# A decoder trunk with 32 experts per layer: weights by whole matrices instead of quarters of four experts

### Which function is being tuned?

```python
def grouped_experts(xt, e_idx, gate, w_gate, w_up, w_down):
    ...
    def expert_block(args):
        xb, e = args
        hb = jax.nn.silu(xb @ w_gate[e]) * (xb @ w_up[e])     # (., 1024) @ (1024, 512), twice
        return hb @ w_down[e]                                 # (., 512) @ (512, 1024)
    ...
    return jax.ops.segment_sum(y_sorted * w_sorted[:, None], sorted_tok, num_segments=n_tok)

def reference(x, ...):
    h = x
    for layer in range(2):
        h = h + mixer(layer, rmsnorm(h, ...))                 # GLA, then FoX
        h = h + hier_moe(rmsnorm(h, ffn_norm[layer]), ...)
    return rmsnorm(h, final_norm)
```

### Which lines change?

A piece in a round is now one whole matrix of one expert: four pieces of gate, four of up, four of down. Each partition receives one run of 16 KB (8 rows of gate or up, 4 rows of down) where it received four runs of 4 KB. The first round of each layer keeps the quarters, and so does down of its last round. The slots of gate, up and down of a whole round are released each when the last matmul of all four pieces has run, where each piece had its own release. So that a partition's rows of down are contiguous, hidden column 4p+f is now turned to partition p, in all rounds. The code path for overflowing experts is altered too; in these executions it does not run. The diff, cut:

```diff
+            def part_of_four(layer, e, k):
                 if k < 8:
                     ...
-                return expert_w_down[layer].rearrange("e (c p) d -> p e c d", p=P)[
-                    :, bass.ds(e, n), f, :]
+                return expert_w_down[layer].rearrange("e (p c) d -> p e c d", c=FC)[
+                    :, bass.ds(e, JB), k - 8, :]
+
+            def whole_matrix(layer, e, which):
+                w = (expert_w_gate, expert_w_up, expert_w_down)[which][layer]
+                return w.rearrange("e (p c) n -> p e (c n)", c=(DC, DC, FC)[which])[:, bass.ds(e, 1), :]
...
+            def expert_piece(ph, rd, k, held=None):
+                dst, arrived, _ = ph.home(rd, k)
+                if rd.split_down if k >= 8 else rd.split:
+                    sp.dma_start(dst.rearrange("p (j n) -> p j n", j=JB),
+                                 part_of_four(ph.layer, rd.times(JB), k)).then_inc(arrived, 16)
+                else:
+                    e = held[k % JB] if ph.overflow else rd.times(JB, k % JB)
+                    sp.dma_start(dst.unsqueeze(1), whole_matrix(ph.layer, e, k // JB)).then_inc(arrived, 16)
...
+            def await_left(ph, rd, k):
+                last = ph.number(rd, 1)
+                if k < 8 and rd.split and k < 6:
+                    sp.wait_ge(ph.quarters_used, 6 * ph.layer + k + 1)
+                elif k >= 8 and rd.split_down and k < PIECES - 1:
+                    n = 3 if rd.split else 6
+                    sp.wait_ge(ph.fourths_used, 6 * ph.layer + n - 3 + k - 7)
+                elif k >= 8:
+                    sp.wait_ge(ph.y_full, at_round(last, 2, 0))
+                elif k == 6 if rd.split else k < JB:
+                    sp.wait_ge(ph.gate_full, last)
+                else:
+                    sp.wait_ge(ph.up_full, last)
...
-                with sp.Fori(1, ph.n_iter) as it:
-                    for k in range(span):
-                        sp.wait_ge(ph.pieces_used, ph.used(span * it + k - RING + 1))
-                        expert_piece(ph, it, k)
+                def whole(rd):
+                    for k in range(PIECES):
+                        if k < RING:
+                            await_left(ph, Round(rd.it, rd.off - 1), k + JB)
+                        else:
+                            await_left(ph, rd, k - RING)
+                        expert_piece(ph, rd, k)
...
+                def whole_gate_or_up(rd, r, a):
+                    ws = []
+                    for j in range(JB):
+                        home, arrived, value = ph.home(rd, JB * a + j)
+                        pe.wait_ge(arrived, value)
+                        ws.append(home.rearrange("p (c f) -> p c f", c=DC))
+                    for c in range(DC):
+                        if a == 0 and c % 4 == 0:
+                            pe.wait_ge(ph.xg_ready, at_round(r, 2, c // 4 + 1))
+                        for j in range(JB):
+                            mm = pe.matmul(PS[quarter(j), a, :], xgT[:, c, quarter(j)], ws[j][:, c, :],
+                                           start=(c == 0), stop=(c == DC - 1))
+                    mm.then_inc((ph.gate_full, ph.up_full)[a], 1)
...
-                            mm = pe.transpose(PS[:, 6, f * P:(f + 1) * P], hid[:, f * P:(f + 1) * P], ident[:])
+                    hid4 = hid.rearrange("p (q f) -> p f q", f=FC)
+                    for f in range(FC):
+                        mm = pe.transpose(PS[:, 6, f * P:(f + 1) * P], hid4[:, f, :], ident[:])
```

More of the change, by code:

```diff
@@ L320, in freed, with __init__, times @@
             ins.then_inc(bank_free[JOBS[name][0]], 1)
+        class Round:
+            def __init__(self, it, off, split=False, split_down=False):
+                self.it, self.off, self.split, self.split_down = it, off, split, split or split_down
+                self.first = isinstance(it, int) and 2 * it + off == 0
+            def times(self, per, n=0):
+                return 2 * per * self.it + per * self.off + n
         class Phase:
-            def __init__(self, tag, n_iter, layer, base, overflow):
-                self.tag, self.n_iter, self.layer, self.base, self.overflow = tag, n_iter, layer, base, overflow
+            def __init__(self, tag, layer, base, overflow):
+                self.tag, self.layer, self.base, self.overflow = tag, layer, base, overflow
                 self.sel_ready = sem(f"{tag}_sel_ready")
@@ L336, in __init__ @@
                 self.hidT_ready = sem(f"{tag}_hidT_ready")
-                self.y_left_full = sem(f"{tag}_y_left_full")
+                self.gate_full = sem(f"{tag}_gate_full")
+                self.up_full = sem(f"{tag}_up_full")
+                self.y_full = sem(f"{tag}_y_full")
                 self.y_ready = sem(f"{tag}_y_ready")
@@ L340, in __init__ @@
                 self.h_added = sem(f"{tag}_h_added")
-                self.pieces_used = sem(f"{tag}_pieces_used")
+                self.quarters_used = sem(f"{tag}_quarters_used")
+                self.fourths_used = sem(f"{tag}_fourths_used")
+                self.n_rounds = EXTRA // JB if overflow else ROUNDS
                 self.before = 0 if overflow else layer * ROUNDS
@@ L345, in __init__ @@
                 self.col0 = NE if overflow else 0
-            def home(self, it, k):
-                if self.overflow:
[L350 to L370, removed]
+            def home(self, rd, k):
+                if rd.first and k in ANNEX and not self.overflow:
+                    return annex[k - ANNEX[0]], annex_landed[k - ANNEX[0]], 16 * (self.layer + 1)
+                fill = PIECES * rd.off + k
+                if not self.overflow:
+                    fill += self.base - (0 if rd.first and k < ANNEX[0] else len(ANNEX))
+                return ring[:, fill % RING, :], self.landed[fill % RING], 16 * (3 * rd.it + fill // RING + 1)
@@ new lines, in rounds @@
+            def rounds(self, eng, body):
+                if self.overflow:
+                    with eng.Fori(0, self.n_rounds // UNROLL) as it:
+                        for u in range(UNROLL):
+                            body(Round(it, u))
+                    return
+                body(Round(0, 0, split=True))
+                with eng.Fori(0, self.n_rounds // UNROLL - 1) as it:
+                    for u in range(UNROLL):
+                        body(Round(it, 1 + u))
+                body(Round(self.n_rounds // UNROLL - 1, 1, split_down=True))
@@ L372, in trunk, with number @@
+            def number(self, rd, n=0):
+                return rd.times(1, n + self.before + START)
+        main = [Phase("moe", l, MOE_BASE[l], False) for l in range(2)]
+        over = [Phase(f"ovf{l}", l, 0, True) for l in range(2)]
         QUARTERS = 2 * TC
@@ L398, in await_used @@
                     return
-                l = 0 if i < FOX_BASE else 1
-                n = i - MOE_BASE[l]
-                sp.wait_ge(main[l].pieces_used, main[l].used(n + 1 if n < ANNEX[0] else n + 1 + len(ANNEX)))
+                await_left(main[0], Round(ROUNDS // UNROLL - 1, 1, split_down=True), PIECES + i - FOX_BASE)
             def cols(i, w, n0):
@@ L411, in rows @@
                       w.rearrange(f"({order}) n -> p c n", p=P)[:, c0:c0 + 4, :])
[L413 to L420, removed]
-                else:
-                    sp.dma_start(dst, expert_source(ph.layer, JB * r, JB, k12)).then_inc(arrived, 16)
@@ new lines, in part_of_four @@
+            def part_of_four(layer, e, k):
+                if k < 8:
+                    w = expert_w_gate if k % 2 == 0 else expert_w_up
+                    cc = k // 2
+                    return w[layer].rearrange("e (p c) f -> p e (c f)", c=DC)[
+                        :, bass.ds(e, JB), 2 * cc * FF:2 * (cc + 1) * FF]
+                return expert_w_down[layer].rearrange("e (p c) d -> p e c d", c=FC)[
[3 more added lines that the diff above has]
+                return w.rearrange("e (p c) n -> p e (c n)", c=(DC, DC, FC)[which])[:, bass.ds(e, 1), :]
@@ L446, in experts @@
-                with sp.Fori(1, ph.n_iter) as it:
-                    for k in range(span):
-                        sp.wait_ge(ph.pieces_used, ph.used(span * it + k - RING + 1))
-                        expert_piece(ph, it, k)
+                first, last = Round(0, 0, split=True), Round(ROUNDS // UNROLL - 1, 1, split_down=True)
+                for k in range(PIECES):
+                    if k not in ANNEX:
+                        n = k if k < ANNEX[0] else k - len(ANNEX)
+                        if n < RING:
+                            await_used(ph.base + n - RING)
+                        else:
+                            await_left(ph, first, n - RING)
+                    elif l == 0:
+                        await_evacuated(sp, *[f"g_o{hh}" for hh in range(GH)])
+                    else:
+                        await_full(sp, f"f_s{FH - 2}", f"f_s{FH - 1}")
+                    expert_piece(ph, first, k)
@@ new lines, in whole @@
+                def whole(rd):
```

(190 more changed lines are left out.)

48 lines of the change are left out of this document (removed).

### What does the profiler show before the change?

The page is one execution under the profiler, slowest core; times in us unless marked ns, Lnnn a source line. Parts: engine busy times, 40 slices in busy tenths (PEclk is TensorE's granted clock), DMA queues, the critical chain, the costliest instruction groups (busy, mean ns, idle before and its releaser), DMA issues.

```text
span 1274.9 us, 13481 instructions
## 1 busy us (share of the span) xinstructions
PE 956.9 (75%) x5555; PEld 453.1 (36%) x5555; DVE 194.0 (15%) x511; ACT 168.7 (13%) x350; POOL 79.7 (6%) x143
## 2 busy tenths in 40 slices
PE   7999996757575757575899999987766666665754
PEld 6655542313131313131576874531222222131311
DVE  2042311101010101010301252410101011010102
ACT  1343210100000000000310162200010001001002
POOL 1000085000000000000000000550000000000000
PEclk9999999888898989898999999996878888888978
DMA  9844679999999999999983425599999999999996
GB/s 348 302 191 154 242 314 409 409 409 409 409 409 409 410 410 410 410 409 409 388 301 133 159 105 198 212 409 409 409 410 409 410 410 409 409 410 410 410 409 247
DMA packets 126945, 444.23 MB, mean 348 GB/s; under 512 B 11545, under 2 KB 11553, under 8 KB 126898
## 3 DMA queue, kind: packets, MB, share of 16 engines
q1 hardware_dynamic: 126386, 443.56, 88.6%
q10 hardware_dynamic: 512, 0.02, 0.0%
HBM read 442.50 MB, written 1.05 MB: 348 GB/s over the span
## 4 chain that ended last, share of the span: by engine, by line
DMA 51%; PE 35%; SPq 10%; DVE 2%; issue 1%; ACT 1%; DVEq 0%; ACTq 0%
DMA ring<-in_expert_w_up_dram 26%; DMA ring<-in_expert_w_down_dram 24%; SPq L422 10%; PE ps L654 9%; PE ps L666 7%; PE ps L832 5%; PE ps L678 4%; PE ps L851 4%; PE ps L814 1%; PE ps L860 1%; PE ps L785 1%; PE ps L633 1%; PE ps L933 1%; PE ps L626 0%; PE ps L917 0%
## 5 line engine op out<-in xcount | busy, mean ns | idle before, releaser
L832 PE MATMUL ps<-ring,area 128*32 128x512 f32 x1984 | 286.7, 716 | 169.4 <-DMA ring<-in_expert_w_up_dram 96.9
L851 PE MATMUL ps<-ring,area 128*32 128x512 f32 x1024 | 156.6, 744 | 88.9 <-DMA ring<-in_expert_w_down_dram 82.4
L832 PEld LDWEIGHTS ps<-ring,area 128*32 128x32 f32 x1984 | 62.0, 122 | 379.2 <-issue 162.3
L851 PEld LDWEIGHTS ps<-ring,area 128*32 128x32 f32 x1024 | 32.2, 125 | 183.4 <-DMA ring<-in_expert_w_down_dram 102.5
L1440 DVE TENSOR_TENSOR h<-h,ps 128x512 f32<-128x512 f32 x64 | 44.0, 688 | 323.0 <-PE ps L860 323.0
L654 PE MATMUL ps<-xT,ring 128*128 128x256 f32 x384 | 83.5, 379 | 0.0
L1435 DVE TENSOR_TENSOR area<-area,ps 128x512 f32<-128x512 f32 x16 | 11.0, 688 | 455.5 <-PE ps L832 428.1
L814 PE MATMUL ps<-area,xn 128*128 128x128 f32 x512 | 62.9, 283 | 19.6 <-DVE area L1413 17.8
L654 PEld LDWEIGHTS ps<-xT,ring 128*128 128x128 f32 x384 | 72.9, 190 | 10.3 <-issue 0.5
L814 PEld LDWEIGHTS ps<-area,xn 128*128 128x128 f32 x512 | 60.0, 196 | 31.3 <-DVE h L1440 25.1
L626 PEld LDWEIGHTS ps<-ident 128*128 128x128 f32 x424 | 53.1, 205 | 29.4 <-issue 29.4
(11 more groups left out here) (231 smaller groups left out, 679.2 us busy)
## 6 DMA issues: line engine op xcount, KB each, us to landing
ring<-in_expert_w_down_dram SPq DMA_DIRECT2D x64, 2048.0 KB, 23.8
ring<-in_expert_w_gate_dram SPq DMA_DIRECT2D x62, 2048.0 KB, 23.8
ring<-in_expert_w_up_dram SPq DMA_DIRECT2D x62, 2048.0 KB, 23.7
ring<-in_gla_w_in_dram SPq DMA_DIRECT2D x6, 2048.0 KB, 18.7
ring<-in_kv_w_dram SPq DMA_DIRECT2D x4, 2048.0 KB, 21.0
ring<-in_fox_w_in_dram SPq DMA_DIRECT2D x4, 2048.0 KB, 19.9
ring<-in_gla_w_out_dram SPq DMA_DIRECT2D x2, 2048.0 KB, 11.3
area<-in_expert_w_gate_dram SPq DMA_DIRECT2D x2, 2048.0 KB, 9.6
```

Of the source, the lines that this page charges most:

```text
L832: mm = pe.matmul(PS[js, k % 2, :], xgT[:, c, js], w[:, j, c2, :], start=(c == 0), stop=(c == DC - 1))
L851: mm = pe.matmul(PS[js, 2 + half, :], hidT[:, f, js], w[:, j, half * HALF:(half + 1) * HALF], start=(f == 0), stop=(f == FC - 1))
```

### What were the times without the change?

| what | value |
| --- | --- |
| time, median of three runs | 1277.07 us (1275.85 to 1278.27) |
| span of the profiled execution | 1274.9 us |
| DMA, mean over the span | 348 GB/s, 444.23 MB |
| TensorE matmul busy | 956.9 us (75%) |
| VectorE, ScalarE, GpSimd busy | 194.0, 168.7, 79.7 us |
| chain that ended last, by engine | DMA 51%, TensorE 35%, SyncE's queue 10% |

### What happened to the run time?

New time over old: 0.9734, so faster.

The changed kernel takes 1243.49 us (median of four runs, 1241.84 to 1244.15) against 1276.74 us before: the ratio is 0.9734 with a 95% interval of 0.972 to 0.9747, so 33 us less. The profiled execution has a span of 1242.3 us; before it was 1274.9.

What follows compares the result with a forecast made beforehand. The prediction took transfers to bound the kernel in the expert rounds. From 1277 us it took 34 for longer runs and gave back 3 for coarser waits, making 1246 us, range 1234 to 1279.

Steps and rivals of the forecast that it cites:

- The rounds are bound by transfers: Expert rounds, 300 to 600 us: transfers set the pace, DMA share 1.03 at 409 GB/s, TensorE busy for 194 us.
- A fixed 9 ns and 75.6 ns per 2 KB: Time of one run on one of sixteen engines; a 16 KB run would take about 614 ns, 427 GB/s.
- Whole matrices carry 335.5 MB, 34 us less: Whole matrices, 80 of 96 pieces per layer: 820 us at 409 GB/s, 786 at 427, so 34 us less.
- 3 us given back for coarser waits at the edges of the rounds: Edges of the rounds: coarser waits were to cost 3 us of the gain.
- Four slots of the ring that come free together still come free early enough: Expert rounds: four slots released together would still keep the transfer queue full; TensorE needs about 9.2 and 9.8 us for four.
- The predicted margins: Gate finished about 30 us after down landed, its slots wanted at 39; up and down leave some 10 us as well.
- The other side, feared and given a small chance: TensorE idles about 10 us between bursts, its clock falls, gate is released too late; slower got 0.12.
- 13 to 14 us for four pieces: TensorE burst at the fallen clock, sixteen matmuls taking 3.30 rather than 1.97 us; gate then released too late.
- 4 us in each of 14 rounds: Loss from late gate releases at the fallen clock; about 1300 us if longer runs bring nothing beside that.
- Another fear, that long runs are cut into 4 KB packets: Transfers of whole matrices: cutting would give no change, called likelier than the slow side; the same time got 0.12.

### Why was the prediction right?

The main cause is the length of the runs, the stretches of bytes that lie one behind the other in memory: with 16 KB instead of 4 KB in a run the transfers flow at 428 GB/s instead of 409.5. With everything else of the change kept, whole matrices cut into 4 KB runs took 1278.78 us, in 8 KB runs 1255.52, in the 16 KB runs of the change 1243.49, and in 2 KB runs 1327.23 (one run). Where the bytes come from did not matter: with 4 KB pieces from four experts' matrices, in the order and with the releases of the change, the kernel took 1278.85 us. A rate and sixteen engines give the time of one run on one engine, size times 16 over rate:

| run | rate, GB/s | one run, ns | less 75.4 ns per 2 KB | 335.5 MB, us | time of the kernel, us |
| --- | --- | --- | --- | --- | --- |
| 2 KB | 387 | 84.7 | 9.3 | 867 | 1327.23 |
| 4 KB | 409.5 | 160.0 | 9.2 | 819 | 1278.78 |
| 8 KB | 421.5 | 311.0 | 9.4 | 796 | 1255.52 |
| 16 KB | 428 | 612.5 | 9.3 | 784 | 1243.49 |

The four points lie on one line, as far as the rates can be read: at 16 KB half a GB/s more or less is 0.7 ns. So the fixed part is about 9 ns. Whether it arises in the engines or in what they read from was not tried. The fifth column differs from row to row by 48, 23 and 12 us, the last by 48.5, 23.3 and 12.0: in the rounds every microsecond of transfer is a microsecond of the kernel. Taken as a limit, 2 KB in 75.4 ns on sixteen engines is 435 GB/s, an estimate from the table. The Trainium skill, page "DMA: Bandwidth & Descriptors", section "Where 436 GB/s comes from", names 435.2 GB/s as the ceiling of the ports into SBUF; by that rule longer runs still would bring at most 1.7% more rate, an estimate, and the limit read from these four kernels agrees with it. The same page of the Trainium skill, section "Why small descriptors are slow (HBM only)", speaks of about 3 cycles fixed per packet; at the 850 MHz that the page gives for the fabric this is 3.5 ns, an estimate too. Measured here are about 9 ns per run, and the measurement decides.

Point by point:

- *The rounds are bound by transfers.* Right. The DMA share is 1.01 in the rounds after the change, and the time follows the rate one for one, as the table shows.
- *A fixed 9 ns and 75.6 ns per 2 KB, extrapolated from 2 and 4 KB runs to 427 GB/s for 16 KB.* Right: 428 GB/s, 9.3 and 75.4 ns. Two rates of the trace before were enough, since both were read where transfers alone set the pace.
- *Whole matrices carry 335.5 MB, 34 us less.* A little small, in part by rounding (at 409 and 427 GB/s it is 34.6 us): from 409.5 to 428 GB/s these bytes take 35.4 us less, and 16 KB against 4 KB runs in the same kernel differ by 35.3 us.
- *3 us given back for coarser waits at the edges of the rounds.* The size is right, 2.5 us by the kernels that have the new order with 4 KB runs (1278.8 against 1276.3 us). 35.4 less 2.5 is 32.9; measured were 33.25. The reason given is not what the traces show, so that the size fits is partly luck. The loss that can be seen lies between the layers. These are the chains of waits from the last combining matmuls of layer 0 to the first matmul of the next layer's attention that reads weights, before (L860 to L887) and after (L962 to L989); L626 and L690 are filler matmuls, which wait for nothing in the program:

```profile
612.11 3.65 PE ps L860 x8
616.48 3.78 issue
620.26 2.98 PE ps L626 x16
627.29 3.61 PE ps L887 x16
```

```profile
593.67 3.65 PE ps L962 x8
598.04 3.44 issue
601.47 1.64 PE ps L690 x8
603.11 4.13 issue
607.24 2.07 PE ps L690 x8
613.98 3.61 PE ps L989 x16
```

From start to start that is 15.2 us before and 20.3 after, and in the four kernels of the experiments 20 to 22 us. The difference is a second gap, 3.8 to 4.6 us long, in the middle of the sixteen filler matmuls; the profile names nothing that TensorE waited for in it, while the transfers went on. Other stretches win a part of it back: in the profile with 4 KB runs layer 0's last combining starts 2.8 us earlier than in the kernel before. What causes the gap stays open, and there is one profile of each kernel.
- *Four slots of the ring that come free together still come free early enough.* Right. The next two excerpts show one round of the changed kernel. First the timeline (start, duration, engine and line):

```profile
382.64 1.76 SPq L457 DMA_DIRECT2D ring<-in_expert_w_down_dram  x4
...
394.96 9.85 PE L900 MATMUL ps<-ring,area 128*32 128x512 f32 x64 [12.37 <-DMA ring<-in_expert_w_up_dram]
...
405.01 1.91 SPq L457 DMA_DIRECT2D ring<-in_expert_w_gate_dram  x4
...
414.54 8.60 PE L923 MATMUL ps<-ring,area 128*32 128x512 f32 x64 [8.08 <-DMA ring<-in_expert_w_down_dram]
...
423.20 1.76 SPq L457 DMA_DIRECT2D ring<-in_expert_w_up_dram  x4
```

Gate was used up at 382.6 us, when the four down transfers were issued into its slots; up, the last that was under way, landed at 394.9. That leaves 12 us. Up was used up at 405.0 with down landing at 414.5 (9.5 us), and down at 423.2. The chain of waits of the same kernel has the rest (start, duration), the landing of the next gate:

```profile
406.59 27.39 DMA ring<-in_expert_w_gate_dram
433.98 0.23 issue
434.21 8.81 PE ps L900 x64
443.03 0.33 SPq L457
```

It landed at 434.0, 11 us after down had been used up. The predicted margins were about 10 us.

- *The other side, feared and given a small chance: TensorE idles between bursts, its clock falls, and releases come late.* The first half happened. In 300 to 600 us the mean granted clock was 0.82 of the 2.4 GHz level where it was 0.89; in the second layer, from 850 to 1150 us, it was 0.80 and 0.82. Idle stretches of 8 to 13 us lie before the bursts of up and down, and the filler matmuls are gone from the whole rounds as well. The burst that follows such a stretch starts at the 1.2 GHz level and ends at the 2.4 GHz level (the window, TensorE's busy time and matmuls come first; the last three columns are granted clock, DMA share and GB/s):

```profile
395.00:400.00 5.00, 5.00 (x24) 1.29 (x28) 0.00 (x0) 0.00 (x0) 0.00 (x0) 0.50 1.00 426
400.80:404.50 3.70, 3.70 (x40) 1.05 (x32) 0.00 (x0) 0.00 (x0) 0.00 (x0) 1.00 1.00 425
```

The second half did not happen: I had feared 13 to 14 us for four pieces, which is a burst at the lower level from end to end (24 matmuls in 5.0 us make 13.3 us for sixty-four), and the sixty-four matmuls of a burst took 7.1 us at the upper level alone and at most 9.95 us in any round of whole matrices, so the 10 us of room were not used up. The kernel with 4 KB runs and the same bunching has a clock of 0.73 from 200 to 220 us and holds 410 GB/s there. So the lower clock did not lower the rate of the transfers. The price put on this fear does not add up either: 4 us in each of 14 rounds are 56 us, which makes about 1333 us without a gain from longer runs, and about 1300 only with it.
- *Another fear, that long runs are cut into 4 KB packets.* They were not: 65502 packets instead of 126945, which is 384 fewer for each of 160 whole pieces.

What did not show in the sum is the queue of SyncE, which issues the transfers. In the chain of waits that ended last its issuing was 10% of the span before and is 3% after. With 4 KB runs and the new order four issues take 12 to 15 us in the rounds of whole matrices from 200 us on, with 16 KB runs 1.8 to 2.7. Two of each, 4 KB first:

```profile
204.75 14.36 SPq L457 DMA_DIRECT2D ring<-in_expert_w_down_dram  x4
227.71 12.50 SPq L457 DMA_DIRECT2D ring<-in_expert_w_gate_dram  x4
```

```profile
206.15 1.75 SPq L457 DMA_DIRECT2D ring<-in_expert_w_down_dram  x4
228.08 1.97 SPq L457 DMA_DIRECT2D ring<-in_expert_w_gate_dram  x4
```

That looks like a large saving and is none: the transfers ahead in the queue keep all engines busy meanwhile (a DMA share of 1.03 with 4 KB runs), and the difference in rate between the two kernels is what the fixed 9 ns per run explains by itself.

### What carries over to other kernels?

Where a profile shows transfers at a DMA share of 1 for long, compute the time of one run on one engine (size times 16 over the rate) at two run lengths that the trace already has; the line through them tells what a longer run would bring before anything is built. Here it gave 427 GB/s, and 428 were measured. Each doubling of the run brought half of what the one before it had: 48, 23 and 12 us. Lay out matrices so that a partition's share of a piece is one contiguous run, and pay with coarser releases only as far as the ring's slack covers the longest burst of the engine that frees it.

### What did the runs show of the hardware that was not expected?

- The time of a run on one transfer engine has one fixed part, about 9 ns, from 2 KB up to 16 KB (387, 409.5, 421.5 and 428 GB/s), and 16 KB count as one packet: 65502 packets instead of 126945.
- Where the 2 MB come from, in one contiguous block or as 4 KB pieces of 16 KB pitch in four blocks, made no difference: 409 to 410 GB/s both ways, 1278.78 and 1278.85 us.
- Four issues held SyncE's queue for 12 to 15 us with 512 runs in each transfer and for 1.8 to 2.7 us with 128. The engines were busy throughout in both, at DMA shares of 1.03 and 1.01.
- After idle stretches of 8 to 13 us TensorE's bursts started at the 1.2 GHz level (granted clock 0.50) and went over to the 2.4 GHz level within the burst. Even so the matmuls of gate and up took 678 ns each in the mean, less than the 716 ns of the kernel before, where they came in groups of sixteen with short waits between them.
